# Where the first eight weight units land, how they are cut, and new orders, in an encoder layer on eight cores

### What does this kernel compute?

```python
mk, mv = jnp.split(rms_norm(mem, mem_norm_g) @ mem_w_kv, 2, axis=-1)
mk = rms_norm(mk.reshape(B, -1, MEM_HEADS, HEAD_DIM), mem_k_norm_g)
mv = mv.reshape(B, -1, MEM_HEADS, HEAD_DIM)
u = rms_norm(x, norm_g[i]) @ w_in[kind][j]
u_mix, u_memq, u_gate = jnp.split(u, [MIXER_IN[kind], MIXER_IN[kind] + MEM_WIDTH], axis=-1)
y_mix = sliding_window_sink_attention(u_mix, a_q_norm_g[j], a_k_norm_g[j], a_sink[j])
y_mem = memory_cross_attention(u_memq, mem_q_norm_g[i], mk, mv)
y = jnp.concatenate([y_mix, y_mem], axis=-1) * jax.nn.silu(u_gate)
x = x + y @ w_out[i]
```

### What does the change do?

- Units 0 to 7 are cut anew. A unit now holds 1024 columns of one kind for two slices k: even units the keys and values of k = 2i and 2i+1, odd units the first queries of the same two. Each is read with whole 4 KB rows, where before each row was two pieces of 2 KB from two places.
- Units 4 to 7 land in `y`, `tmp` and `u_norm`, and wait for no raw place. Unit 8 takes the place of unit 0. The loads of the memory features, into `y`, wait until units 4 and 5 are split.
- Units 0 and 1 are loaded and split in halves, where before it was unit 0 alone.
- The loads of constants and tokens stand behind unit 8.
- TensorE does the keys and values of two slices, then the queries of the same two. There are 12 warm-up products in place of 8, and the orders of all engines are new.

```diff
 KVQ, Q1, G0, MEM, G1, G2, OUT, UNITS = 0, 8, 12, 16, 20, 24, 26, 36
 RAW_RING, W_RING, P_RING, S_RING = 4, 5, 4, 3
-WARM_UPS = 8
+WARM_UPS = 12
+
 ...
@@ PE_TEXT, its first lines @@
-first_hi.0 first.0 halo.0 q0.0 first_hi.1 first.1 halo.1 q0.1 first_hi.2 first.2 halo.2 q0.2 first_hi.3 first.3 halo.3
-q0.3 first_hi.4 first.4 halo.4 q0.4 first_hi.5 first.5 halo.5 q0.5 first_hi.6 first.6 halo.6 q0.6 first_hi.7 first.7
 ...
+first_hi.0 first.0 halo.0 first_hi.1 first.1 halo.1 q0.0 q0.1 first_hi.2 first.2 halo.2 first_hi.3 first.3 halo.3 q0.2
+q0.3 first_hi.4 first.4 halo.4 first_hi.5 first.5 halo.5 q0.4 q0.5 first_hi.6 first.6 halo.6 first_hi.7 first.7 halo.7
 ...
@@ SP_TEXT @@
-x.0 half.0 half.1 x.1 unit.1 x.2 unit.2 unit.3 x.3 unit.4 unit.5 x.4 unit.6 consts unit.7 tokens.0 tokens.1 unit.8
-halo unit.9 mem_features.0 unit.10 mem_features.1 unit.11 mem_features.2 unit.12 mem_features.3 unit.13 mem_tokens.0
-unit.14 mem_tokens.1 unit.15 unit.16 unit.17 unit.18 unit.19 unit.20 unit.21 unit.22 unit.23 unit.24 unit.25 unit.26
-unit.27 unit.28 unit.29 unit.30 unit.31 unit.32 unit.33 unit.34 unit.35
+x.0 half.0.0 x.1 half.0.1 half.1.0 half.1.1 x.2 unit.2 unit.3 x.3 unit.4 unit.5 x.4 unit.6 unit.7 unit.8 tokens.0
+tokens.1 consts unit.9 halo unit.10 unit.11 mem_features.0 unit.12 mem_features.1 unit.13 mem_features.2 unit.14
+mem_features.3 unit.15 mem_tokens.0 unit.16 mem_tokens.1 unit.17 unit.18 unit.19 unit.20 unit.21 unit.22 unit.23
+unit.24 unit.25 unit.26 unit.27 unit.28 unit.29 unit.30 unit.31 unit.32 unit.33 unit.34 unit.35
 ...
@@ waits and places @@
+        def unit_place(j):
+            if RAW_RING <= j < Q1:
+                return (y[:, 0:4, :].rearrange("p a b -> p (a b)"), y[:, 4:8, :].rearrange("p a b -> p (a b)"),
+                        tmp[:].rearrange("p a b -> p (a b)"), un[:].rearrange("p a b -> p (a b)"))[j - RAW_RING]
+            return raw[:, j % RAW_RING, :]
         def wait_raw(eng, j):
-            eng.wait_ge(raw_full[j % RAW_RING], 16 * (j // RAW_RING + (j % RAW_RING > 0)))
+            if RAW_RING <= j < Q1:
+                eng.wait_ge(land_full[j - RAW_RING], 16)
+            else:
+                later = (j - Q1) // RAW_RING + 1 if j >= Q1 else 0
+                eng.wait_ge(raw_full[j % RAW_RING], 16 * (later + (j % RAW_RING >= HALVED)))
+        def half_cols(part):
+            return slice(part * 512, (part + 1) * 512)
 ...
@@ -382,22 +402,20 @@
                                  xT[:, first:end]).then_inc(xT_full[i], 16)
             def unit_source(j):
                 if j < Q1:
-                    return w[j // 2:j // 2 + 5:4, :, j % 2 * 512:j % 2 * 512 + 512]
+                    return w[j // 2 + 4 * (j % 2)]
                 return w[j + (4 if G0 <= j < MEM else -4 if MEM <= j < G1 else 0)]
-            def load_half(i):
-                cols = slice(i * 512, (i + 1) * 512)
-                sp.dma_start(raw[:, 0, cols], w[4 * i, :, 0:512]).then_inc(first_full[i], 16)
+            def load_half(j, part):
+                cols = half_cols(part)
+                sp.dma_start(raw[:, j, cols], unit_source(j)[:, cols]).then_inc(first_full[j][part], 16)
             def load_unit(j):
-                if j >= RAW_RING:
-                    wait_lo(sp, j - RAW_RING)
-                dst, src = raw[:, j % RAW_RING, :], unit_source(j)
-                if len(src.shape) == 3:
-                    dst, src = dst.rearrange("p (u n) -> p u n", u=2), src.rearrange("u p n -> p u n")
-                sp.dma_start(dst, src).then_inc(raw_full[j % RAW_RING], 16)
+                if j >= Q1:
+                    wait_lo(sp, j - (RAW_RING if j >= Q1 + RAW_RING else Q1))
+                sp.dma_start(unit_place(j), unit_source(j)).then_inc(
+                    land_full[j - RAW_RING] if RAW_RING <= j < Q1 else raw_full[j % RAW_RING], 16)
             def load_consts():
                 for dst, src in ((ident[:], ident_d), (gn[:], gains), (slope_dist[:], alibi), (snk[:], sink)):
@@ -410,6 +428,9 @@
                 sp.dma_start(halo_tok, halo_d).then_inc(tok_full[2], 16)
             def load_mem_features(i):
+                if i % 2 == 0:
+                    wait_lo(sp, 4 + i // 2)
                 sp.dma_start(tile_pair(y, i), memT[:, i * 512:(i + 1) * 512]).then_inc(memT_full[i], 16)
             def load_mem_tokens(t):
@@ TensorE @@
+            def first_unit(k):
+                return 2 * (k // 2)
+            def first_cols(k, width=512):
+                return slice(k % 2 * 512, k % 2 * 512 + width)
 ...
             def first_queries(k):
-                wait_hi(pe, k)
-                wait_lo(pe, k)
+                j = first_unit(k) + 1
+                wait_hi(pe, j, k % 2)
+                wait_lo(pe, j, k % 2)
                 for a, b in PASSES:
                     for t in range(TILES):
-                        last = pe.matmul(acc[2 + t][:], x_part(k, a, slice(t * P, (t + 1) * P)), weights(k, b, slice(512, 1024)),
+                        last = pe.matmul(acc[2 + t][:], x_part(k, a, slice(t * P, (t + 1) * P)), weights(j, b, first_cols(k)),
                                          start=(k == 0 and (a, b) == (0, 0)), stop=(k == KT - 1 and b == 1))
                         if k == KT - 1 and b == 1:
                             last.then_inc(acc_done, 1)
-                if k < KT - 1:
+                if k % 2 == 1 and k < KT - 1:
                     last.then_inc(unit_done, 1)
```

More of the change, by code:

```diff
@@ L36 @@
 RAW_RING, W_RING, P_RING, S_RING = 4, 5, 4, 3
-WARM_UPS = 8
+WARM_UPS = 12
+HALVED = 2
 X_LOADS = ((0,), (1,), (2, 3), (4, 5), (6, 7))
@@ L66 @@
[L66 to L70, removed]
@@ L71 @@
-scores.10 o0.3.1 o1.3.0 o1.3.1 scores.11 p.8@0 o0.4.0 o0.4.1 p.9@1 o1.4.0 p.10@2 o1.4.1 o0.5.0 pv.9@0 p.11@1 o0.5.1
-o1.5.0 o1.5.1 pv.11@2 o0.6.0 o0.6.1 o1.6.0 o1.6.1 o0.7.0 o0.7.1 o1.7.0 o1.7.1 end.0 end.1 end.2 end.3 end.4
+first_hi.0 first.0 halo.0 first_hi.1 first.1 halo.1 q0.0 q0.1 first_hi.2 first.2 halo.2 first_hi.3 first.3 halo.3 q0.2
+q0.3 first_hi.4 first.4 halo.4 first_hi.5 first.5 halo.5 q0.4 q0.5 first_hi.6 first.6 halo.6 first_hi.7 first.7 halo.7
+q0.6 q0.7 q1.0.0 q1.0.1 q1.1.0 q1.1.1 r@2 q1.2.0 q1.2.1 q1.3.0 q1.3.1 keys.0@2 q1.4.0 q1.4.1 q1.5.0 q1.5.1 q1.6.0
@@ new lines @@
+q1.6.1 q1.7.0 q1.7.1 g0.0.0 keys.1@2 g0.0.1 g0.1.0 g0.1.1 g0.2.0 g0.2.1 g0.3.0 g0.3.1 g0.4.0 g0.4.1 g0.5.0
+queries.0.0@2 g0.5.1 g0.6.0 g0.6.1 g0.7.0 g0.7.1 mem.0.0 mem.0.1 queries.0.1@2 mem.1.0 mem.1.1 mem.2.0 mem.2.1 mem.3.0
+mem.3.1 mem.4.0 mem.4.1 mem.5.0 mem.5.1 halo_keys@2 mem.6.0 mem.6.1 mem.7.0 mem.7.1 scores.0 g1.0.0 queries.1.0@2
+g1.0.1 g1.1.0 scores.1 g1.1.1 g1.2.0 mem_keys.0@0 g1.2.1 scores.2 g1.3.0 p.0@2 g1.3.1 g1.4.0 g1.4.1 scores.3 p.1@2
+g1.5.0 g1.5.1 g1.6.0 scores.4 g1.6.1 p.2@2 pv.0@1 g1.7.0 scores.5 g1.7.1 p.3@1 pv.1@2 g2.0 g2.1 queries.1.1@2 pv.3@1
@@ L73 @@
+g2.2 g2.3 g2.4 g2.5 g2.6 pv.2@2 scores.6 p.4@1 mem_keys.1@2 g2.7 o0.0.0 o0.0.1 pv.4@1 o1.0.0 o1.0.1 scores.7 o0.1.0
+o0.1.1 o1.1.0 p.5@0 o1.1.1 p.6@1 o0.2.0 o0.2.1 scores.8 o1.2.0 pv.5@2 p.7@0 scores.9 pv.6@1 o1.2.1 scores.10 o0.3.0
+o0.3.1 pv.7@2 p.8@1 scores.11 p.9@0 o1.3.0 o1.3.1 p.10@2 o0.4.0 o0.4.1 pv.9@1 p.11@0 o1.4.0 o1.4.1 o0.5.0 pv.11@2
+o0.5.1 o1.5.0 o1.5.1 o0.6.0 o0.6.1 o1.6.0 o1.6.1 o0.7.0 o0.7.1 o1.7.0 o1.7.1 end.0 end.1 end.2 end.3 end.4
 """
 ACT_TEXT = """
-x_hi.0 w_hi.0.0 w_hi.0.1 x_hi.1 w_hi.1 x_hi.2 x_hi.3 w_hi.2 w_hi.3 x_hi.4 x_hi.5 w_hi.4 w_hi.5 x_hi.6 x_hi.7 w_hi.6
@@ L81 @@
[L81 to L84, removed]
+x_hi.0 w_hi.0.0 x_hi.1 w_hi.0.1 w_hi.1.0 w_hi.1.1 x_hi.2 x_hi.3 w_hi.2 w_hi.3 x_hi.4 x_hi.5 w_hi.4 w_hi.5 x_hi.6
@@ new lines @@
+x_hi.7 w_hi.6 w_hi.7 w_hi.8 token_squares.0 token_squares.1 squares.0 squares.1 halo_part w_hi.9 values_hi.0
+values_hi.1 squares.2 squares.3 r_diag w_hi.10 halo_squares w_hi.11 mem_hi.0 mem_hi.1 r_bc token_squares.2 w_hi.12
+mem_hi.2 mem_hi.3 sinks.0 keys_hi.0 w_hi.13 mem_hi.4 w_hi.14 mem_hi.6 mem_hi.5 mem_hi.7 squares.4 w_hi.15 keys_hi.1
+token_squares.3 w_hi.16 sinks.1 sinks.2 squares.5 token_squares.4 even_values w_hi.17 q_hi.0.0 w_hi.18 w_hi.19
+halo_values_hi w_hi.20 q_hi.0.1 w_hi.21 tanh.1 tanh.0 w_hi.22 w_hi.23 halo_keys_hi squares.6 mem_values_hi.0 w_hi.24
@@ L85 @@
+q_hi.1.0 exp.0 w_hi.25 exp.1 p_hi.0 sinks.3 w_hi.26 exp.2 squares.7 p_hi.1 sinks.4 mk_hi.0 mem_values_hi.1 exp.3
+w_hi.27 p_hi.2 sinks.5 exp.4 w_hi.28 p_hi.3 sinks.6 exp.5 q_hi.1.1 y_hi.0.0 tanh.2 w_hi.29 tanh.3 y_hi.0.1 p_hi.4
+mk_hi.1 sinks.7 w_hi.30 exp.6 w_hi.31 tanh.4 exp.7 p_hi.5 p_hi.6 w_hi.32 exp.8 p_hi.7 y_hi.1.0 exp.9 w_hi.33 exp.10
+p_hi.8 y_hi.1.1 p_hi.9 exp.11 w_hi.34 p_hi.10 p_hi.11 w_hi.35 y_hi.2.1 y_hi.2.0
 """
 DVE_TEXT = """
-x_lo.0 w_lo.0.0 w_lo.0.1 x_lo.1 w_lo.1 x_lo.2 x_lo.3 w_lo.2 w_lo.3 x_lo.4 x_lo.5 w_lo.4 w_lo.5 x_lo.6 x_lo.7 w_lo.6
@@ L98 @@
-p_lo.9 p_lo.10 w_lo.35 gated.9 p_lo.11 gated.11 y_lo.2.0 y_lo.2.1
+x_lo.0 w_lo.0.0 x_lo.1 w_lo.0.1 w_lo.1.0 w_lo.1.1 x_lo.2 x_lo.3 w_lo.2 w_lo.3 x_lo.5 x_lo.4 w_lo.4 w_lo.5 x_lo.6
```

(75 more changed lines are left out.)

22 lines of the change are left out of this document (2 added, 20 removed).

### What did one profiled run look like?

The page is one execution under the profiler, slowest core; times in us unless marked ns, Lnnn a source line. Parts: engine busy times, 40 slices in busy tenths (PEclk is TensorE's granted clock), DMA queues, the critical chain, the costliest instruction groups (busy, mean ns, idle before and its releaser), DMA issues.

```text
span 152.6 us, 2550 instructions; the slowest of 8 cores (148.1 to 152.6 us)
## 1 busy us (share of the span) xinstructions
PE 139.7 (92%) x826; PEld 121.3 (80%) x826; DVE 115.6 (76%) x261; ACT 98.6 (65%) x213; POOL 38.1 (25%) x54
## 2 busy tenths in 40 slices
PE   7289699994999999899999999999999999899992
PEld 7168388882788999785889989998887898698882
DVE  0156694334899999999999999999999999753043
ACT  4162772059999999876599797689679099621000
POOL 8500000201648007000402575110623006600000
PEclk9969999999699999999999999999999999999998
DMA  4999988999999954396923407100763400000025
GB/s 84 133 360 216 315 148 239 341 252 273 308 317 285 378 166 136 121 347 211 309 99 137 137 4 222 57 4 0 206 202 119 160 4 2 0 0 0 0 84 191
DMA packets 9483, 25.07 MB, mean 164 GB/s; under 512 B 1216, under 2 KB 1984, under 8 KB 9472
## 3 DMA queue, kind: packets, MB, share of 16 engines
q1 hardware_dynamic: 9472, 24.93, 54.1%
HBM read 23.87 MB, written 1.05 MB: 163 GB/s over the span
## 4 chain that ended last, share of the span: by engine, by line
PE 48%; DVE 19%; DMA 16%; SPq 5%; ACT 5%; issue 3%; POOL 2%; DVEq 0%
DMA raw<-in_w 16%; PE acc L1021 15%; PE acc L989 8%; DVE w_split L676 8%; PE turn L1090 5%; PE sc L1073 5%; PE turn L962 5%; PE turn L1155 4%; PE acc L981 3%; ACT w_split L500 3%; POOL p_score L469 2%; DVE q_split L808 2%; PE turn L1168 2%; SPq L407 2%; PE sc L1084 1%
## 5 line engine op out<-in xcount | busy, mean ns | idle before, releaser
L676 DVE TENSOR_TENSOR w_split<-raw,w_split 128x1024 fp32r<-128x1024 f32 (+1 forms) x37 | 44.7, 1220 | 14.6 <-ACT w_split L500 10.2
L500 ACT ACTIVATE w_split<-raw 128x1024 fp32r<-128x1024 f32 x35 | 36.8, 1056 | 15.0 <-DMA raw<-in_w 12.4
L989 PE MATMUL acc<-xn,w_split 128*128 128x256 f32 x240 | 31.2, 285 | 0.0
L989 PEld LDWEIGHTS acc<-xn,w_split 128*128 128x128 f32 x240 | 29.6, 191 | 0.1
L1021 PE MATMUL acc<-w_split,y_split 128*128 128x512 f32 (+1 forms) x120 | 28.9, 390 | 0.0
L1021 PEld LDWEIGHTS acc<-w_split,y_split 128*128 128x128 f32 x120 | 21.5, 188 | 3.9
L469 POOL TENSOR_TENSOR p_score<-p_score,rinv 128x512 f32<-128x512 f32 x12 | 15.6, 1310 | 30.1 <-DVE rinv L867 30.1
L635 ACT ACTIVATE p_score<-p_score,nmax 128x129 f32<-128x129 f32 (+1 forms) x40 | 16.4, 412 | 6.9 <-DVE nmax L860 6.8
L459 POOL TENSOR_TENSOR ur<-uvar,half 128x8 f32<-128x8 f32 (+1 forms) x8 | 13.0, 1626 | 11.2 <-DVE uvar L735 8.9
L962 PE MATMUL turn<-w_split,xn 128*128 128x512 f32 x48 | 13.1, 435 | 2.2 <-DVE w_split L676 2.2
L962 PEld LDWEIGHTS turn<-w_split,xn 128*128 128x128 f32 x48 | 10.0, 212 | 4.9 <-DVE w_split L676 2.7
(11 more groups left out here) (106 smaller groups left out, 195.5 us busy)
## 6 DMA issues: line engine op xcount, KB each, us to landing
raw<-in_w SPq DMA_DIRECT2D x35, 512.0 KB, 5.4
x_tok<-in_x SPq DMA_DIRECT2D x2, 512.0 KB, 12.1
y<-in_memT SPq DMA_DIRECT2D x4, 256.0 KB, 11.2
gate<-in_mem SPq DMA_DIRECT2D x2, 512.0 KB, 7.3
gate<-in_xT SPq DMA_DIRECT2D x3, 320.0 KB, 8.3
out<-x_tok SPq DMA_DIRECT2D x3, 256.0 KB, 2.1
raw<-in_w SPq DMA_DIRECT2D x2, 256.0 KB, 6.7
p_score<-in_halo SPq DMA_DIRECT2D x1, 256.0 KB, 11.8
```

The costliest lines, as they stand in the source:

```text
L500: act.activation(ws[:, j % W_RING, 0, :], raw[:, j % RAW_RING, :], ACT.Copy).then_inc(w_hi, 1)
L676: dve.tensor_tensor(ws[:, j % W_RING, 1, cols], raw[:, j % RAW_RING, cols], ws[:, j % W_RING, 0, cols].bitcast(F32), ALU.subtract).then_in ...
L989: last = pe.matmul(bank[:, i * TOK:(i + 1) * TOK], weights(j, b, slice(first_col + i * P, first_col + (i + 1) * P)), x_part(k, a, slice(0, ...
```

### What were the times without the change?

| what | us |
|---|---|
| time, median of 2 runs | 156.87 (155.86 to 157.88) |
| the profiled execution, its own time | 154.9 |
| its span on the slowest core (core 3) | 152.6 |
| spans of the 8 cores | 148.1 to 152.6 |
| TensorE (PE) busy in the span | 139.7 (92%) |
| VectorE (DVE) busy | 115.6 (76%) |
| ScalarE (ACT) busy | 98.6 (65%) |
| GpSimd (POOL) busy | 38.1 (25%) |
| DMA queue of the loads | 24.93 MB, 54.1% of 16 engines |
| DMA and its queue (SPq) in the chain of waits | 16% and 5% |

### What did the forecast say?

Bounds: loads of the first 38 us and TensorE, which they hold up; then TensorE and VectorE, nearly full. Terms of 5.3 us less 1.3 leave 4.0: 156.9 to 152.9, with new orders 152.6 us, range 149.0 to 156.5.

### Did it help?

New time over old: 0.9633, so faster.

The changed kernel takes 150.91 us (median of 11 runs, 149.34 to 161.64), the kernel before on the same chip 156.68 us (median of 10, 154.91 to 163.75). The ratio is 0.9633, with an interval of 0.958 to 0.9686: 3.7% faster, 5.8 us between the medians. The profiled execution took 151.56 us, and its slowest core, now core 6, has a span of 148.7 us. Times here are medians of all executions; ratios and their intervals leave out the executions in which some cores ran slower than usual.

What follows compares the result with a forecast made beforehand.

Steps and rivals of the forecast that it cites:

- Unit 8 ahead of the tokens closes the gap of 2.2 us before 38 us: TensorE before 38 us: its wait for unit 8, loaded behind 1 MB of tokens, should go, 2.2 us.
- The half clock behind that gap, 1.7 us: TensorE after the wait for unit 8: clock of 0.76 over 7 us should return to full, 1.7 us.
- Twelve warm-up products in place of eight, 0.8 us: TensorE's start: warm-up until about 6.7 us avoids the early 1.7 us clock loss in perhaps half the cases, 0.8 us.
- Faster first loads, 0.6 us less waiting between 8 and 24 us: TensorE's 1.25 us idle between 16 and 24 us: loads without place waits and with longer rows take about half, 0.6.
- 1.3 us off for a full VectorE and for unit 9, and 0.3 us for the new orders: Toward the end: full VectorE and unit 9 waiting about 1 us cost 1.3 us; new orders gain a little.
- The way to the other side, late tokens and late statistics with 158 us: Unit 9 and late tokens open an equally long gap with clock loss, VectorE's statistics come later: 158 us.

### Why was the prediction right, and where it was not?

**The outcome, and what carries it.** The kernel became 5.8 us faster (ratio 0.9633). The main cause is that unit 8, the first unit of the second queries (`q1`), is there in time: it lands at 24.6 us in place of 33.4 us (medians of the eight cores), the wait of 0.5 to 2.4 us for it is gone on every core, and the second queries start at 32.55 us in place of 35.85 us. What stands behind them does not give this back: it takes 113.75 us in place of 115.0 us. Two parts of the change bring it, about half each. With the constants and tokens loaded ahead of unit 8 again, unit 8 landed at 30.8 us and the kernel took 153.41 us, 2.5 us more. With the faster first stage alone, and all orders and loads behind it as before, the kernel took 153.68 us beside 156.07 us, 2.4 us less. The late constants and tokens need engine lists made for them: with the old lists behind the first stage the kernel took 161.35 us, slower than before (ratio 1.029).

**The time.** Forecast 152.6 us with a range of 149.0 to 156.5, measured 150.9. The direction and the range held; the gain was 4.3 us in the forecast and 5.8 us measured. That the two are so near is in part luck. Two terms of the sum, 1.7 and 0.8 us for the clock, brought nothing, 1.3 us were taken off for losses that did not come, and one effect was not in the sum at all: the slowest core came nearer to the others. Over 11 to 13 executions the mean core became 4.2 us shorter and the slowest 5.5 us.

**Unit 8 ahead of the tokens closes the gap of 2.2 us before 38 us: right.** After the change no core has a gap there. With the tokens put back ahead, gaps of 0.4 to 1.0 us came back on four cores and the kernel took 153.41 us. Only part of that was the gap: the rest came from the statistics of the tokens (`r_diag`), which ScalarE had to do behind the late unit, and for which TensorE waited 2.53 us on one core. The forecast read the 11.89 us of unit 8's load as the price of the tokens ahead of it. With only the order of loads and of the engines changed that load took 6.5 us (median of the cores), which bears this out. In the changed kernel it takes 15.1 us, longer than before, and yet lands 8.8 us sooner, being issued at 9.4 us in place of 21.1 us. The early issue by itself is worth little: with units 4 to 7 back in the ring of raw places it was issued at 19.5 us and landed at 25.9 us. What counts is what stands in line ahead of it.

**The half clock behind that gap, 1.7 us: seen, and worth nothing at the end.** The forecast had such a loss behind each long idle time. Of the five cores that idled 1.7 us or more ahead of the second queries in the profile before, two (3 and 5) ran part of them at half clock. From the start of the second queries to the end of their span they took 114.7 and 115.3 us, the six others 114.5 to 115.8 us. The stretch behind makes up for it.

**Twelve warm-up products in place of eight, 0.8 us: failed.** With 8 in place of 12 the changed kernel took 149.53 us, no slower. The clock fell to 0.82 of full on average between 8 and 16 us on one core, as the forecast had it, and its second queries still started at 32.7 us. What was taken as a cost was spent on waiting for weights in any case.

**Faster first loads, 0.6 us less waiting between 8 and 24 us: the size was right, one of the two reasons was not.** The idle time of TensorE in that stretch fell from 1.7 to 0.9 us (medians of the cores), and the loads ran at 306 GB/s in place of 266 from 5 to 25 us. Of the forecast's two reasons, longer rows brought nothing that shows: with rows of 2 KB for units 2 to 7 the rate was 307 GB/s and the time 150.95 us, with an interval of the ratio that overlaps that of the change. Loading units 4 to 7 without a wait for a raw place brought about 1.5 us (152.44 us without it). That did not come as an earlier start of the second queries (32.55 us with and without it), but as later weights and statistics that are no longer late.

**1.3 us off for a full VectorE and for unit 9, and 0.3 us for the new orders: the step that failed most.** The forecast took the part behind 45 us as fixed by a full VectorE. VectorE is as full as before between 80 and 100 us (19.8 of 20 us), but it gets its work sooner: from 32 to 38 us it is busy 5.9 of 6 us in place of 3.1 (medians of the cores). Nothing had to come off, and all behind the start of the second queries became 1.25 us shorter. Unit 9, feared to come 1 us late behind the tokens, lands 3.0 us sooner (32.6 in place of 35.6 us), and no core's TensorE waited for it in the second queries. The new orders were no trifle beside the new loads: with the old ones the kernel took 161.35 us, 10 us more than the change.

**The way to the other side, late tokens and late statistics with 158 us: real.** That is what the kernel with the old orders of the engines showed: on its slowest core VectorE waited 5.2 us for the constants and TensorE 2.84 us for unit 9. The new lists are what avoids it.

**What stays open.** Whether the two halves are worth more together than apart. The new orders and loads with the old first stage took 155.25 us beside 156.07 us, 0.8 us less, and with the 2.4 us of the first stage alone that leaves 2.6 of the 5.8 us over. But these are medians of four runs. On the mean core the two halves took off 2.6 and 2.2 us and the whole change 4.2 us, so nothing is left over there; the surplus is on the slowest core alone, and four executions do not settle it. As for orders against loads, all with the new first stage: old lists with old loads ran at 153.68 us beside 156.07 us (0.985), new lists with the tokens ahead of unit 8 at a ratio of 0.986, old lists with the new loads at 1.029, new lists with the new loads at 0.963. So new lists bring nothing that shows until the loads are moved. The halves of unit 1, the new cut and TensorE's new order inside the first stage were not run apart from the rest of it.

### What carries over to other kernels?

Where every engine works through a fixed list, an order of loads and the orders of the engines are one thing: moving 1.3 MB of constants and tokens behind a unit was worth 2.5 us with lists made for it, and with lists made for the old loads the kernel lost 10 us. When undoing part of such a change, compare the whole list of loads: the memory features and memory tokens, left two units late, made ScalarE wait up to 5.1 us here, and a kernel that was 2.4 us faster than before without that looked no faster. Read when a load lands and not how long it takes, as the load of unit 8 took 3.4 us longer after the change and landed 8.8 us sooner. Read a rate over the whole stretch in which the loads run: 2 KB rows looked slower in one stretch of 10 us (292 against 306 GB/s) and were not over 20 us. And for a metric that is the slowest of eight cores, read the moment at which each core passes a stage: it showed that the gap ahead of unit 8 differed by 1.9 us between cores, which one core's profile cannot show.

### What did the runs show of the hardware?

- A fall of TensorE's clock to 1.2 GHz did not follow from the length of the idle time alone. In the profile before, idle times of 3.31 us, and of 1.80 us on core 5, were followed by half clock, and one of 1.80 us on core 2 was not; in the kernel with the tokens ahead of unit 8 one of 2.53 us was not, and in the changed kernel waits of 1.11 and 0.62 us, with two products between, were: granted clock 0.50 from 17 to 20 us on core 6. That core ends last. The Trainium skill, page "TensorE: Matmul & The Clock Gate", Part 1, says that the throttled clock is the default and that activity releases it; these runs agree in that each of the falls named here came behind idle time.
- Half clock was free where TensorE would have waited for weights anyway (8 warm-ups, second queries at 32.7 us) and at the start of the second queries in the kernel before. It was not free on core 6 of the changed kernel, where no wait was left behind it: a clock of 0.79 over 8 us costs 1.7 us there and the idle time between 8 and 24 us is 1.4 us above the median, 3.1 us together as an estimate, and its second queries start 2.8 us behind the median of the other cores.
- Rows of 2 KB and of 4 KB loaded at the same rate, 307 and 306 GB/s (mean of eight cores, 5 to 25 us).
